# Second mixer's entry: the second token half's post-norm sum and residual ahead of the first half's statistics and scaling

## What was changed

With a post-norm (the second block), ACT does the second half's post-norm sum ahead of both statistics and writes all eight high parts of the first half behind both. On DVE, for s > 3 * LAYERS (both mixers of the second block), the second half's gain and residual come ahead of the first half's scaling, and both scalings ahead of all low parts. The first block's order is unchanged.

```diff
@@ act_mix_in
             if post:
                 post(0)
                 high(e, t, 2)
+                post(1)
                 stats(0)
-                post(1)
-                act_xh(e, s, 0, range(4), gain)
                 stats(1)
-                act_xh(e, s, 0, range(4, KB), gain)
+                act_xh(e, s, 0, range(KB), gain)
@@ dve_mix_in
             gained(0)
             added(0)
-            dve_scale(e, tr, 0)
-            gained(1)
-            added(1)
-            dve_xl(e, s, 0, range(4), gain)
-            dve_scale(e, tr, 1)
+            if s > 3 * LAYERS:
+                gained(1)
+                added(1)
+                dve_scale(e, tr, 0)
+                dve_scale(e, tr, 1)
+                dve_xl(e, s, 0, range(4), gain)
+            else:
+                dve_scale(e, tr, 0)
+                gained(1)
+                added(1)
+                dve_xl(e, s, 0, range(4), gain)
+                dve_scale(e, tr, 1)
             dve_xl(e, s, 0, range(4, KB), gain)
             dve_xl(e, s, 1, range(KB), gain)
```

## The computation

```python
def rmsnorm_2(x, w):
    xf = x.astype(jnp.float32)
    y = xf * lax.rsqrt(jnp.mean(xf * xf, axis=-1, keepdims=True) + RMS_EPS)
    return (y * w.astype(jnp.float32)).astype(x.dtype)
...
    for i in range(DEPTH):
        f = swiglu_ffn(rmsnorm_2(x, ffn1_norm_pre[i]), ffn1_w_in[i], ffn1_w_out[i])
        x = x + 0.5 * rmsnorm_2(f, ffn1_norm_post[i])

        h = rmsnorm_2(x, mix_norm_pre[i])
        p = h @ mix_w_in[i]
...
```

## The kernel as it stood

| | before |
|---|---|
| time, median of 3 | 2749.48 us (2748.6 to 2750.87) |
| profiled execution: time / span | 2748.98 / 2747.2 us |
| PE busy | 2701.4 us, 98% |
| DVE busy | 1558.7 us, 57% |
| ACT busy | 1469.5 us, 53% |
| POOL busy | 877.3 us, 32% |
| chain that ended last | PE 93%, ACT 3%, DVE 2%, issue 1% |

### Its profile

How to read it: one execution, slowest core, us unless ns; L and a number is a source line. 1 busy time by engine, 2 the same in 40 slices (tenths; PEclk the granted TensorE clock), 3 DMA queues, 4 the chain that set the end, 5 groups by cost and what they waited for, 6 DMA issues and landing times.

```text
span 2747.2 us, 46434 instructions
## 1 busy us (share of the span) xinstructions
PE 2701.4 (98%) x17272; PEld 2345.3 (85%) x17272; DVE 1558.7 (57%) x2445; ACT 1469.5 (53%) x2150; POOL 877.3 (32%) x461
## 2 busy tenths in 40 slices
PE   9999999999999999999999999999999899999999
PEld 7878898888878898888879999978878799999787
DVE  5543855545543855545546786345455467853554
ACT  5545665445445565445445844754455457446543
POOL 0017563000016666000018754720000186547100
PEclk9999999999999999999999999999999999999999
DMA  6655446655555446656657742466565486425664
GB/s 213 185 176 158 131 138 192 184 186 183 185 177 156 124 146 198 185 184 184 187 158 177 163 92 71 156 190 186 181 187 187 139 193 153 94 71 169 185 188 141
DMA packets 368441, 449.99 MB, mean 164 GB/s; under 512 B 32526, under 2 KB 266128, under 8 KB 368240
## 3 DMA queue, kind: packets, MB, share of 16 engines
q1 hardware_dynamic: 366768, 445.82, 55.5%
q10 hardware_dynamic: 544, 0.95, 0.1%
q0 software_dynamic: 928, 0.45, 0.1%
HBM read 446.06 MB, written 1.05 MB: 163 GB/s over the span
## 4 chain that ended last, share of the span: by engine, by line
PE 93%; ACT 3%; DVE 2%; issue 1%; DMA 0%; POOL 0%; SPq 0%; DVEq 0%; ACTq 0%
PE PS L514 28%; PE PS L516 27%; PE PS L515 27%; PE PS L687 1%; PE PS L1086 1%; ACT wh L542 1%; PE PS L664 1%; PE PS L1153 1%; PE PS L796 1%; PE PS L1143 1%; PE PS L626 1%; ACT xh L1294 1%; PE PS L1026 1%; PE PS L934 1%; PE PS L887 1%
## 5 line engine op out<-in xcount | busy, mean ns | idle before, releaser
L542 ACT ACTIVATE wh<-ring 128x1024 fp32r<-128x1024 f32 x848 | 892.3, 1056 | 895.3 <-PE PS L514 862.5
L550 POOL TENSOR_TENSOR wl<-ring,wh 128x1024 fp32r<-128x1024 f32 (+1 forms) x340 | 811.1, 2402 | 1671.5 <-ACT wh L542 1670.7
L550 DVE TENSOR_TENSOR wl<-ring,wh 128x1024 fp32r<-128x1024 f32 x508 | 621.5, 1226 | 620.1 <-ACT wh L542 619.8
L514 PE MATMUL PS<-wh,xh 128*128 128x512 f32 x1600 | 631.8, 395 | 8.4 <-DVE xl L1831 8.4
L516 PE MATMUL PS<-wh,xl 128*128 128x512 f32 x1600 | 622.7, 389 | 0.0
L515 PE MATMUL PS<-wl,xh 128*128 128x512 f32 x1600 | 621.4, 388 | 0.0
L514 PE MATMUL PS<-xh,wh 128*128 128x256 f32 x1888 | 557.1, 295 | 1.8 <-DVE xl L1831 1.7
L515 PE MATMUL PS<-xl,wh 128*128 128x256 f32 x1888 | 538.2, 285 | 0.0
L516 PE MATMUL PS<-xh,wl 128*128 128x256 f32 x1888 | 537.7, 285 | 0.0
L514 PEld LDWEIGHTS PS<-xh,wh 128*128 128x128 f32 x1888 | 365.8, 194 | 18.4 <-issue 11.9
L515 PEld LDWEIGHTS PS<-xl,wh 128*128 128x128 f32 x1888 | 366.1, 194 | 6.3 <-issue 6.2
(11 more groups left out here) (292 smaller groups left out, 2553.1 us busy)
## 6 DMA issues: line engine op xcount, KB each, us to landing
ring<-in_ffn_w_in_dram SPq DMA_DIRECT2D x352, 256.0 KB, 3.0
ring<-in_mix_w_in_dram SPq DMA_DIRECT2D x256, 256.0 KB, 3.8
ring<-in_w_in_dram SPq DMA_DIRECT2D x200, 256.0 KB, 3.0
ring<-in_ffn_w_gate_dram SPq DMA_DIRECT2D x176, 256.0 KB, 2.9
ring<-in_ffn_w_up_dram SPq DMA_DIRECT2D x176, 256.0 KB, 3.1
ring<-in_ffn_w_down_dram SPq DMA_DIRECT2D x176, 256.0 KB, 2.7
ring<-in_ffn_w_out_dram SPq DMA_DIRECT2D x176, 256.0 KB, 2.8
ring<-in_w_branch_dram SPq DMA_DIRECT2D x32, 256.0 KB, 2.9
```

Source lines behind the costliest of these rows:

```text
L514: first_ = mm(o, w[0], x[0], start=start, stop=False, skip_group_check=True)
L542: act_(dst, src, ACT.Copy).then_inc(hi_ready, 1)
L550: (engine or v_).tensor_tensor(dst, src, part_views(t, wh)[0], ALU.subtract).then_inc(lo[t.slot()], 1)
```

## On the chip

Run time stayed within half a per cent, down by 0.17%.

| | before | after |
|---|---|---|
| time, median of 13 runs each | 2749.43 us (2748.59 to 2752.55) | 2744.59 us (2741.76 to 2747.71) |
| ratio after / before | | 0.9983, 95% interval 0.9975 to 0.9990 |
| profiled execution: time / span | 2748.98 / 2747.2 us | 2745.03 / 2743.3 us |
| PE busy | 2701.4 us | 2699.8 us |

A forecast was written before the change was run, and what follows sets the result against it. TensorE, busy for 98% of the span, was taken as the bound, with time to win only at its waits. Two entries at 2.2 us each give 4.4 us: 2749.5 - 4.4 = 2745.1 us, range 2742.7 to 2747.6.

The forecast's parts named there:

- The chain's term: At each second mixer's entry, second statistics start near 2186.4 instead of 2189.03; projection begins 2.2 us earlier, 4.4 us for two.
- The clock's term: At each entry, a longer unbroken idle before the transposes can shift the clock's rise, about 1 us either way.
- What follows is paced by TensorE and should move along: Behind each entry, the work keeps TensorE's pace and moves earlier with the projection; no loss was counted.
- The way to slower: Per entry, low clock some 4 us longer (1.9 us lost), POOL stretching DVE's scaling (1.6 us): 2752 us; slower 0.04.

## Review

### Why the prediction was right, and where it was not

**The main cause.** The second token half's post-norm sum and residual no longer stand behind the first half's statistics and scaling. With TensorE's waits at the entry filled by products whose results nobody reads, so that its clock was high in both, the new order took 2742.48 us and the old one 2747.68: 5.2 us by the order alone, of which the traces of the two show 2.1 us at each entry; the change as made brought 4.84 us (2749.43 to 2744.59, ratio 0.9983, 0.9975 to 0.9990). Either half of it alone made the kernel slower: with DVE's new order and ACT's old one it took 2751.75 us, with ACT's new order and DVE's old one 2752.80, against 2748.57 for the kernel before on that chip. ACT and DVE pass the work to and fro several times in this chain, so this reordering pays only if both have it.

Part of what the order takes out of the chain is POOL's doing. In the old order the second half's product started on DVE at 2186.40, behind the first half's scaling, which took 2.44 us while POOL was making low parts; ACT had the sum for it at 2185.00. With a scaling of 0.87 us it could have started then. By these rows up to 1.4 us per entry (an estimate) might also have been won by keeping POOL out of the scaling's way in the old order; no run did that.

**The chain's term.** The prediction had the second statistics at 8.1 us behind the first half's post-norm sum (10.72 before) and the first projection product 2.2 us earlier per entry. Measured: 7.99 us, and 2.49 and 2.52 us. Of the 0.3 us more, 0.1 us stand ahead of the statistics and 0.2 us in ACT's high parts: sixteen in a row took 4.21 us where two rows of 2.2 us were counted. The mechanism held. With the clock high in both orders it came to 2.1 us (15.42 to 13.32); the other 0.4 us were transposes that the old order had to do at the lower clock.

**The clock's term was mis-sized.** The prediction gave the clock "about 1 us per entry either way" and put nothing of it into its sum. It went one way: TensorE's granted clock over the entry rose from 0.57 to 0.83, now that the sixteen transposes follow one another without the wait between the two halves, and the first twenty products start at intervals of 0.12 us instead of 0.21. That was worth 1.9 us at the first layer's entry and 1.4 us at the second's in the two traces, of which the wait for POOL's low part, which the prediction did not have, took back 0.7 us each. The Trainium skill, "TensorE: Matmul & The Clock Gate", Part 1, has a clock of two levels, of which the lower is the resting one and activity releases the higher; the traces agree: with the waits filled by products nobody reads, the granted clock stood at 1.00 through the whole entry.

**"What follows is paced by TensorE and should move along" is the step that failed.** In the profiled pair the entries gained 3.75 and 3.18 us, and the mixers behind them gave back 2.5 and 1.8 us. What the trace after shows of that:

- TensorE's clock fell elsewhere, and for longer. In the first mixer it fell twice between 1570 and 1590 us after (granted clock 0.81 to 0.85), where before it fell once, to 0.66 over 1585 to 1590 us: 0.8 us of lead went there, net of a wait of 0.5 us for ACT that only the kernel before had. In the second mixer it fell to 0.57 and 0.74 over 2395 to 2405 us after, and to 0.71 over 2400 to 2405 us before: 1.5 us of lead. TensorE was busy for all of both stretches; as the clock fell it was at 32 products that give 8 rows each (2392.80 to 2397.36 after). Windows view, before and then after:

```profile
2395.00:2400.00 5.00, 5.00 (x45) 4.88 (x44) 1.04 (x2) 1.62 (x3) 2.38 (x1) 1.00 0.48 101
2400.00:2405.00 5.00, 5.00 (x33) 4.88 (x32) 2.90 (x8) 3.63 (x11) 1.12 (x1) 0.71 0.24 54
```
```profile
2395.00:2400.00 5.00, 5.00 (x27) 4.78 (x26) 2.65 (x6) 3.12 (x10) 0.90 (x1) 0.57 0.16 44
2400.00:2405.00 5.00, 5.00 (x35) 5.00 (x35) 1.21 (x3) 0.95 (x3) 1.48 (x1) 0.74 0.51 82
```

- Where TensorE was ahead it met work that was not: in the delta stage (`pe_delta`) of the first mixer it waited 0.9 us for DVE, which it had not done before, and in the second 2.0 us for ACT instead of 0.5. The second of these only took back what a fall of the clock around 2327 us, which this execution did not have, had cost the kernel before. Another 0.2 us went at a second wait for POOL's low part. Waits of PE after, in the first mixer's stretch 1450 to 1700 us and then the second's, 2198 to 2460 us:

```profile
PE PS L1086 <- DVE W L2312: 0.9, 1, 0.9
```
```profile
PE PS L1116 <- ACT W L1635: 2.0, 1, 2.0
```

- 0.8 us went in the first mixer's output products at an unchanged clock of 1.00: the same 172 products took 20.36 us after and 19.60 before. They took 20.37 with DVE's new order alone, and 19.60 with ACT's new order alone and in either order with these waits filled, so it does not come with the new order as such.

How much of the 4.3 us belongs to the change is open, as there is one trace of each kernel, but the other traces narrow it. In the changed order with TensorE's waits at the entry filled the entries gained the same 6.9 us over the kernel before, and only 2.0 us were given back: 4.9 us were left, the size of the medians' 4.84. Of the losses above, the 1.5 us near 2400 us stand in both traces of the new order and in none of the other four (the same stretch of TensorE's work took 12.45 us against 10.91 to 10.93); the second of the two falls between 1570 and 1590 us stands in one trace alone. Why a lead should make the clock fall for longer no run shows. That the predicted 2745.1 us met the measured 2744.59 is partly luck: a gain at the entries that was put too low (4.4 us against 6.9 in the traces) and a later loss that was not put in at all offset each other.

**The way to slower did not come about.** It needed a clock that stays low for longer, and POOL in the way of the scaling. The clock rose earlier, and DVE's first scaling fell from 2.44 to 0.87 us: it now starts at 2183.63, just behind POOL's low parts, which in this timeline ran from

```profile
2178.56 4.69 POOL L550 TENSOR_TENSOR wl<-ring,wh 128x1024 fp32r<-128x1024 f32 x2 [3.25 <-ACT wh L542]
```

to 2183.25. A free scaling by itself is not the cause: both kernels with one half of the change also had one, of 0.87 and 0.88 us, and were slower.

### What to carry to other kernels

Where two halves pass through a chain across three engines, draw the chain of the half that ends last and let no step of the other half stand in front of it in any engine's order; then change every engine's order together, for half of such a change was worse here than none of it. Read the gain at the place and again behind it: in the traces a lead of 6.9 us won at two entries was 2.6 us at the end in one execution and 4.9 us in another, and the medians say 4.84. An estimate that comes out right is no proof of its terms; follow the lead through the trace to see which of them held.

### What the runs showed of the hardware

- A scaling of 128x512 f32 on DVE took 474 to 486 ns as a rule, and up to 2057 ns while POOL was making low parts. In the profile before, the first of the pair from 2184.03 took 2048 ns and ended at 2186.08, 0.28 us behind POOL's row, which ended at 2185.80. With the old order and TensorE kept busy it again ended 0.28 us behind POOL (2183.91 against 2183.63). POOL's row before:

```profile
2181.11 4.69 POOL L550 TENSOR_TENSOR wl<-ring,wh 128x1024 fp32r<-128x1024 f32 x2 [3.25 <-ACT wh L542]
```

  The Trainium skill, "Trainium Architecture — The Big Picture", section "What this means for kernel authors", says that DVE and GpSimd contend for a shared port pair by an exclusive lock; the trace agrees for the scaling, which ended only behind POOL's instruction. DVE's product and residual ran beside POOL at their usual 1.30 and 1.40 us, so not every DVE instruction waits.
- Keeping TensorE busy through its waits raised the granted clock at the entry to 1.00 and yet brought no difference that can be told from none in the old order (ratio 0.9997, 0.9988 to 1.0006), although the first products ran at the higher pace. In that kernel's profiled execution both entries kept a lead, 2.7 us together; where its other executions lost it was not traced.
- TensorE's clock fell from its higher to its lower level in stretches where TensorE was never idle: in the second mixer near 2400 us in all six traces, with a busy time of 5.00 us in 5.00 (granted clock 0.57 after, 0.71 before).
